# Causal mask of a stick-breaking attention: from TensorE products to the scan's operand and a GpSimd select

### What does this kernel compute?

```python
z = q_blk @ k.T * scale                              # 128 queries, 512 keys
causal = key_pos[None, :] < q_pos[:, None]
log_not = where(causal, log_sigmoid(-z), 0.0)
suffix = cumsum(log_not, reverse=True) - log_not
w = where(causal, exp(log_sigmoid(z) + suffix), 0.0) # beta times product of (1 - beta) to its right
o = w @ v
```

### What was edited?

The mask matmul and its two tables are taken out. A 128x512 table `unseen` holds 1 where a key isn't seen and 0 elsewhere; it takes the place of the broadcast ones as the scan's second operand, and the scan's second operation is max in place of mult. So the running product stays at 1 across unseen keys. GpSimd sets the unseen entries of `beta` to 0 in four 128x128 selects a head, and the multiply waits for them.

```diff
+            step(pool.memset(unseen[:], 0.0))
+            step(pool.affine_select(out=unseen[:, HALF - P:], in_=unseen[:, HALF - P:], compare_op=ALU.is_gt,
+                                    fill=1.0, base=0, pattern=[[-1, P]], channel_multiplier=1))
...
+                elif job[0] == "z":
+
+                    for b in range(3):
+                        wait_read(pool, ("z", job[1], b))
+                        for i, _ in Z_IN[b]:
+                            d = beta[:, z_at[i] + P * i:z_at[i] + P * i + P]
+                            pool.affine_select(out=d, in_=d, compare_op=ALU.is_gt, fill=0.0, base=0,
+                                               pattern=[[-1, P]], channel_multiplier=1).then_inc(beta_masked, 1)
...
-            dve.tensor_copy(ident_r[:], ident[:]).then_inc(consts_cast, 1)
...
-            dve.tensor_scalar(hidden[:], before[:], BIG, BIG, ALU.mult, ALU.subtract).then_inc(consts_cast, 1)
...
                             dve.tensor_tensor_scan(left[:, left_at[i]:left_at[i] + w][:, ::-1],
                                                    rest[:, z_at[i]:z_at[i] + w][:, ::-1],
-                                                   ones[:, 0:1].broadcast_to([P, w]), 1.0,
-                                                   ALU.mult, ALU.mult).then_inc(left_ready, 1)
+                                                   unseen[:, HALF - w:][:, ::-1], 1.0,
+                                                   ALU.mult, ALU.max).then_inc(left_ready, 1)
...
                             dve.wait_ge(left_ready, T * h + n)
+                            dve.wait_ge(beta_masked, T * h + n)
                             ins = dve.tensor_tensor(beta[:, z_at[i]:z_at[i] + w], beta[:, z_at[i]:z_at[i] + w],
                                                     left[:, left_at[i] + 1:left_at[i] + 1 + w], ALU.mult)
...
                             pe.matmul(zt, q[0], k[0], start=True, stop=False, skip_group_check=True)
-                            pe.matmul(zb[:, col + P * i:col + P * i + P], hidden[:], ident_r[:], start=False,
-                                      stop=False, skip_group_check=True)
                             pe.matmul(zt, q[0], k[1], start=False, stop=False, skip_group_check=True)
```

More of the change, by code:

```diff
@@ L320, in trunk @@
         ident = small("ident", [P, P])
-        ident_r = small("ident_r", [P, P], F32R)
         ones = small("ones", [P, P])
         before = small("before", [P, P])
-        hidden = small("hidden", [P, P], F32R)
+        unseen = small("unseen", [P, HALF])
         g_mix = small("g_mix", [P, KD])
@@ L490, in trunk @@
         rg_zeroed = sem("rg_zeroed")
+        beta_masked = sem("beta_masked")
         consts_made = sem("consts_made")
@@ L1617, in _ @@
             hT = (hT_hi, hT_lo)
-            pe.wait_ge(consts_cast, 4)
+            pe.wait_ge(consts_cast, 2)
             for job in JOBS:
```

### What does the profiler show before the change?

One profiled execution on the slowest core, in us unless ns is written; L12 is line 12 of the kernel. 1 busy time (PEld: TensorE's weight loads), 2 busy tenths in 40 slices (PEclk: granted clock), 3 DMA queues, 4 the chain that ended last, 5 costly groups with the idle time before them and its releaser, 6 DMA issues.

```text
span 826.0 us, 9955 instructions
## 1 busy us (share of the span) xinstructions
PE 749.9 (91%) x3403; PEld 604.0 (73%) x3403; DVE 552.5 (67%) x600; ACT 418.8 (51%) x447; POOL 339.8 (41%) x215
## 2 busy tenths in 40 slices
PE   4999999999999999999459999999999999988994
PEld 3877977788877878887147777777777777766783
DVE  5859474553355513954648999899999999864635
ACT  6383633442333423113317777777677667754623
POOL 3250500002110017112116777677777777786211
PEclk9999989999889999999859999999999999988998
DMA  8731322223122265321927999999999999967102
GB/s 249 227 103 51 127 70 98 89 77 102 52 77 76 77 203 206 102 102 28 412 95 246 364 375 362 371 372 369 371 369 382 369 377 371 384 252 267 65 1 102
DMA packets 55880, 173.30 MB, mean 210 GB/s; under 512 B 6792, under 2 KB 25768, under 8 KB 43432
## 3 DMA queue, kind: packets, MB, share of 16 engines
q1 hardware_dynamic: 46040, 146.13, 47.3%
q10 hardware_dynamic: 6352, 14.16, 4.8%
q0 software_dynamic: 3456, 12.58, 4.3%
HBM read 156.08 MB, written 16.78 MB: 209 GB/s over the span
## 4 chain that ended last, share of the span: by engine, by line
PE 61%; DVE 15%; issue 11%; ACT 7%; DMA 3%; POOL 2%; SPq 0%; DVEq 0%; ACTq 0%; POOLq 0%
PE bank L1593 18%; PE bank L1595 17%; PE bank L1594 17%; ACT whi L878 4%; DVE wlo L1176 4%; PE bank L1793 2%; PE bank L1694 1%; DVE heT_lo L1496 1%; DVE xc L1251 1%; DMA raw<-in_w_in_dram 1%; PE bank L1692 1%; DVE he L1491 1%; PE bank L1705 1%; PE bank L1691 1%; PE bank L1759 1%
## 5 line engine op out<-in xcount | busy, mean ns | idle before, releaser
L737 POOL TENSOR_TENSOR wlo<-raw,whi 128x512 fp32r<-128x512 f32 x127 | 257.0, 2031 | 387.4 <-ACT whi L878 387.0
L1176 DVE TENSOR_TENSOR wlo<-raw,whi 128x1536 fp32r<-128x1536 f32 x127 | 295.7, 2337 | 90.6 <-ACT whi L878 83.2
L878 ACT ACTIVATE whi<-raw 128x2048 fp32r<-128x2048 f32 x127 | 243.7, 1920 | 115.5 <-PE bank L1595 109.8
L1593 PE MATMUL bank<-whi,XT_hi 128*128 128x512 f32 x256 | 104.6, 408 | 8.8 <-POOL wlo L737 6.5
L1593 PE MATMUL bank<-hT_hi,whi 128*128 128x512 f32 x256 | 106.4, 416 | 4.2 <-POOL wlo L737 4.2
L1594 PE MATMUL bank<-hT_lo,whi 128*128 128x512 f32 x256 | 104.4, 408 | 0.0
L1595 PE MATMUL bank<-hT_hi,wlo 128*128 128x512 f32 x256 | 104.1, 407 | 0.0
L1595 PE MATMUL bank<-whi,XT_lo 128*128 128x512 f32 x256 | 100.8, 394 | 0.0
L1594 PE MATMUL bank<-wlo,XT_hi 128*128 128x512 f32 x256 | 100.4, 392 | 0.0
L1593 PEld LDWEIGHTS bank<-whi,XT_hi 128*128 128x128 f32 x256 | 48.5, 189 | 26.3 <-issue 15.8
L1593 PEld LDWEIGHTS bank<-hT_hi,whi 128*128 128x128 f32 x256 | 51.2, 200 | 16.3 <-issue 5.0
(11 more groups left out here) (257 smaller groups left out, 1256.1 us busy)
## 6 DMA issues: line engine op xcount, KB each, us to landing
raw<-in_w_exp_gate_dram SPq DMA_DIRECT2D x32, 1024.0 KB, 7.2
raw<-in_w_exp_up_dram SPq DMA_DIRECT2D x32, 1024.0 KB, 7.3
raw<-in_w_exp_down_dram SPq DMA_DIRECT2D x32, 1024.0 KB, 6.9
raw<-in_w_in_dram SPq DMA_DIRECT2D x18, 1024.0 KB, 5.5
expert_out_scratch<-Y SPq DMA_DIRECT2D x16, 512.0 KB, 3.0
gates_scratch<-stage ACTq DMA_DIRECT2D x16, 256.0 KB, 2.4
raw<-in_w_out_dram SPq DMA_DIRECT2D x4, 1024.0 KB, 5.3
raw<-in_w_ple_gate_dram SPq DMA_DIRECT2D x4, 1024.0 KB, 11.3
```

The lines of the kernel that those rows point to most:

```text
L737: pool.tensor_tensor(wlo[c % SPLIT_SLOTS][:, DVE_COLS:], raw[raw_slot[c]][:, DVE_COLS:], whi[c % SPLIT_SLOTS][:, DVE_COLS:].bitcast(F32), ...
L878: act.activation(whi[c % SPLIT_SLOTS][:], raw[raw_slot[c]][:], copy).then_inc(hi_ready, 1)
L1176: dve.tensor_tensor(wlo[c % SPLIT_SLOTS][:, 0:DVE_COLS], raw[raw_slot[c]][:, 0:DVE_COLS], whi[c % SPLIT_SLOTS][:, 0:DVE_COLS].bitcast(F32) ...
L1593: pe.matmul(dst, lhs[0], rhs[0], start=first, stop=False)
```

### How fast was the old version?

| | |
|---|---|
| median of 3 runs | 829.04 us (825.51 to 1075.03) |
| profiled execution | span 826.0 us (its own time) |
| TensorE busy | 749.9 us, 91% of the span |
| VectorE busy | 552.5 us, 67% |
| ScalarE busy | 418.8 us, 51% |
| GpSimd busy | 339.8 us, 41% |
| the 32 mask matmuls | 10.9 us, mean 341 ns |
| the 32 scans | 24.5 us, mean 811 ns |
| attention, 105 to 300 us: TensorE busy, granted clock | 191.56 of 195 us, 0.93 |

### What was expected?

The prediction took TensorE to bound the kernel in the score stage: 13.5 us from shorter score stages plus 2.5 us from the clock made 16 us saved, for 813 us, range 805 to 822.

### What happened to the run time?

New time over old: 0.9727, so faster.

The kernel after took 805.14 us (median of 4 runs, 802.51 to 807.25), the kernel before 828.46 us. The ratio is 0.9727, with a 95% interval of 0.9694 to 0.9760: 23.3 us or 2.7% faster, at the low end of the range of 805 to 822 us (0.14 us inside it) and 7.9 us better than the 813 forecast.

A forecast was written before the change was run, and what follows sets the result against it.

The forecast's parts named there:

- What bounds the kernel there: TensorE, whose 18 instructions fill all 3.86 us of a head's score stage; all the time saved should reach the end.
- The score stage: TensorE's score products without the mask products: about 2.15 us instead of 3.86, 1.7 us for each of 8 heads, 13.5 us.
- The clock: Half-clock stretches behind the score stage, one costing about 1.7 us: a shorter stage with fewer gaps spares 2.5 us in all.
- The total: Whole kernel: 16 us saved; chances 0.42 for faster by over 2%, 0.55 for within 2%, 0.03 for slower.
- What was added lies off the path: GpSimd's four selects, about 1.2 us a head, beside VectorE's unchanged scans; about 8 us of slack left before the transposes.
- The strongest way to slower: Selects run long or hold up VectorE, transposes wait some 3 us a head, 24 us, kernel 840 us; slower given 0.03.

### Why was the prediction right, and where it fell short?

**What bounds the kernel there.** The prediction took TensorE as the bound and let every microsecond saved in the scores reach the end. It did: of the 22.6 us between the two traces, 23.2 were gained in the eight score stages and the projections behind them, and the rest of the kernel lost 0.6. Putting the mask products alone back into the changed kernel, with the selects and the new scan still in, brought the time from 805.1 back to 827.5 us, against 826.8 for the kernel before beside it. The main cause of the gain is that the 32 mask products are gone from between the score products.

**The score stage: 1.7 us a head, 13.5 us in all.** Right. In the steady heads, the six of eight whose scores directly follow transposes, a stage fell from 3.86 to 2.13 us (2.15 forecast), 1.73 us a head or 13.8 us for eight; the other two, which start behind an idle gap of TensorE of 1.7 us, gained a little more, as parts of theirs ran at half clock: 15.0 us in all. The reason given, the change of row count, was right too. A 128-row mask product between 64-row score products costs 0.43 us. The same product on 64 rows cost 0.10 us, and the same 128-row products moved behind all scores, next to the 128-row projection, cost 0.12 us each; this order alone brought the kernel before from 826.8 to 813.5 us (with an output that was off, so only its time counts). So about 0.31 of the 0.43 us lay in the two changes of row count around each product, and the product with its load was the smaller part. The Trainium skill says in "TensorEngine Tiling (Array Packing)", Key Properties, that a change of tiling mode drains TensorE. The trace agrees: the weight load of the mask started 0.43 us behind the product ahead of it, and loads within the 64-row run 0.11 us behind theirs or beside them.

**The clock: 2.5 us.** This is the step that was sized wrongly. The prediction saw the half-clock stretch (1.2 GHz) behind the score stage, priced one at 1.7 us, and counted only one and a half of them. All of them went in the steady heads: in the six there were four slow projections of 6.9 to 7.2 us before and none after, 6.2 us. With the two heads behind an idle gap the projections gained 8.2 us. That is 5.7 us more than forecast, and with 1.5 us more in the stages themselves, where a part of the gain is clock too, most of the 7.9 us by which 813 was missed. The prediction named a shorter stage with fewer gaps as the reason. The length is not it: with all scores issued twice on 64 rows the stage took 4.03 us, longer than before, and no slow projection followed in those heads. What remains is the interrupted flow of products: with 128-row products between the 64-row ones a half-clock stretch came behind 7 of 12 steady stages in two kernels, and without them, or with them at the end or on 64 rows, behind none. So the arrangement brings it in, while how it does so is argued and not shown. The Trainium skill's page "TensorE: Matmul & The Clock Gate" (The HAM clock gate, What's actually happening) tells that activity releases a throttle which is the default; the traces agree so far that the clock fell behind some stages whose queue was held up (to 0.55 for 3.76 us in one) and not behind the dense ones of 4.03 us.

**The total.** That the range held was in part luck: the time lay 0.14 us inside its lower end, and faster by over 2%, which came, had been given 0.42 against 0.55 for within 2%. Two things that the prediction didn't name nearly cancelled. TensorE gained 3.8 us between the first product with `rnn_o` and the first with `attn_o`, as the load of the gates followed the last gate store sooner (2.0 us instead of 4.3), and it lost 4.4 us ahead of the attention and behind it. The mask products alone don't set that load's time, as it came after 2.0 us with them put back too; what does is open.

**What was added lies off the path.** Right in the steady heads: six heads took 46.2 us with the selects and without any mask. The slack was 6.7 us in the fourth head, where about 8 was forecast, because the clock gain brought the transposes forward too. The estimate of 1.2 us for four selects was low, they took 2.0 us (0.30 and 1.74), and the 512-wide scan didn't stay as it was (1.34 us instead of 1.22), though neither reached the path. The kernel without any mask took 801.6 us, ratio 0.9694, against 0.9727 and 0.9707 in two measurements of the changed one, so a cost of up to 3 us is neither shown nor excluded.

**The strongest way to slower.** It didn't come: no transposes waited for the masked weights.

### What carries over to other kernels?

Look at the row counts of neighbouring matmuls before their sizes: a narrow product on 128 rows amid a run on 64 rows cost 0.43 us, and next to other 128-row work 0.12. Moving such products together gave 13 of the 22 us without another engine, in a kernel whose output was off; the order of the products in a shared bank has to be made right before this can be used. When a stage on the bounding engine is cleaned up, look for what follows it as well: here 8.2 of the 23.2 us gained in the attention came from the clock behind the stage. Work moved to idle engines can stay off the path if its end lies ahead of the moment at which the bounding engine asks for it, by 6.7 us here.

### What did the runs show of the hardware?

A second set of score products, 12 more a head without a change of row count, cost 1.9 us a head at full clock, but in the first head, whose scores follow an idle gap of TensorE, the stage took 6.86 us at a granted clock of 0.54, against 3.03 us at 0.65 in the kernel after: what was added there cost 3.8 us, twice as much. The window of the kernel after:

```profile
108.45:111.48 3.03, 3.02 (x13) 0.65 0.03 5
```

Not every head behind such a gap runs at half clock: the fifth head of the kernel after and the first without any mask took 2.09 us.

The select of 128x128 took 0.29 us on GpSimd at the start of the kernel and 0.294 to 0.943 us, median 0.443, beside VectorE's scans. The 512-wide scans took 1339 ns with the table and 1225 ns with the broadcast ones and no selects; whether the table or the selects made them longer isn't separated. The Trainium skill's "SBUF — State Buffer" (SBUF: two separate sides) says that a GpSimd instruction that reads SBUF and a VectorE instruction with two SBUF inputs hold a shared port pair in turns, each for its whole length. The trace agrees for the selects: one that starts during a scan ends 0.09 us after it (162.33 us by its start and length, where the scan ends at 162.24), and in all eight heads the second to fourth select end 0.08 to 0.09 us after a scan does. For the scans it is less plain, as they grew by 0.11 us at most. Single instructions of the fourth head:

```profile
160.90 1.34 DVE L1314 TENSOR_TENSOR_SCAN left<-rest,unseen 128x512 f32<-128x512 f32 x1
161.85 0.48 POOL L786 TENSOR_SCALAR_AFFINE_SELECT beta<-beta 128x128 f32<-128x128 f32 x1 [0.68 <-ACT rest L1003]
```

The rows of the kernel after for the selects, by the view of one line (duration ns min, median, max):

```profile
L786 POOL TENSOR_SCALAR_AFFINE_SELECT beta<-beta x32: 294/443/943, 114.6 to 263.3; 128x128 f32<-128x128 f32 x32
```

The groups of VectorE between 105 and 300 us by shape, first of the kernel after, then of the one without any mask:

```profile
L1314 DVE TENSOR_TENSOR_SCAN left<-rest,unseen 128x512 f32<-128x512 f32 x8 | 10.7, 1339 | 4.3 <-ACT rest L1003 3.5
```

```profile
L1302 DVE TENSOR_TENSOR_SCAN left<-rest,ones 128x512 f32<-128x512 f32 x8 | 9.8, 1225 | 4.3 <-ACT rest L991 3.5
```

The time from the last gate store to the load of the gates was 4.3 and 4.1 us in the traces of the kernel before and of the one with its products last, and 2.0 us with the products back, on 64 rows, without any mask, with the scores twice, and in both traces of the kernel after. What makes it so is open.
